# Splitting weights and attention rows earlier in a two-layer decoder trunk

### What does this kernel compute?

```python
D_MODEL, SEQ, MEM_LEN, MEM_HEADS, MEM_HEAD_DIM = 1024, 512, 256, 4, 64
RNN_BLOCKS, RNN_BLOCK_DIM, DIFF_HEADS, DIFF_QK_DIM = 8, 96, 6, 64
for i in range(2):                       # layer 0: recurrence, layer 1: differential attention
    hn = rmsnorm(h, norm_mix_g[i])
    kv = (mem_n @ w_mem_kv[i]).reshape(B, MEM_LEN, 2, MEM_HEADS, MEM_HEAD_DIM)
    if i == 0:
        u_x, u_g, q_mem = jnp.split(hn @ w_in_a[0], [768, 1536], axis=-1)
        tok = rglru_mixer(u_x, u_g, ...)             # conv, two gates, scan, gelu: 8 blocks of 96
    else:
        q, k, v, q_mem = jnp.split(hn @ w_in_b[0], [768, 1536, 2304], axis=-1)
        tok = diff_attention(q, k, v, ...)           # softmax(0) - lambda * softmax(1), then rmsnorm
    mo = memory_attention(q_mem, kv[:, :, 0], kv[:, :, 1])
    h = h + jnp.concatenate([tok, mo], axis=-1) @ w_out[i]
    h = h + hier_moe(rmsnorm(h, norm_ffn_g[i]), ...)  # 16 experts, top 2 inside the top group
out = rmsnorm(h, final_norm_g)
```

### What was edited?

`high` of OUTA moves on ScalarE from behind the recurrence into its next to last step, and VectorE's `low` of OUTA into the recurrence's loop. GpSimd takes the low part of the first pair of `cat` in both layers, under a semaphore of its own, and the low part of OUTA+1 ahead of the end of memory attention. In layer 1 ScalarE's `high` of OUTB+1 and OUTB+2 move to steps 15 and 21, GpSimd's `low` of OUTB+1 to behind step 20's weights, and TensorE takes the values of step i-3 ahead of the turn of step i-2.

```diff
+            def low_cat(L):
+                pair = slice(0, 2)
+                pool.wait_ge(cat_high, 1 + CAT_PAIRS * L)
+                pool.tensor_tensor(cat_lo[:, pair, :], cat[:, pair, :], cat_hi[:, pair, :].bitcast(F32),
+                                  ALU.subtract).then_inc(cat_low0, 1)
...
             for c in range(RB):
                 put_chunk(c)
+            low(OUTA + 1)
+            low_cat(0)
             pool.wait_ge(m_oev, MS)
-            for n in range(1, 4):
-                low(OUTA + n)
+            low(OUTA + 2)
+            low(OUTA + 3)
...
                 weights(i)
                 if i % HEADS == 3 and i > HEADS:
                     subnorm(i // HEADS - 1)
+                if i == 3 * HEADS + 2:
+                    low(OUTB + 1)
+            low_cat(1)
             pool.wait_ge(d_oev, N)
-            for n in range(1, 4):
-                low(OUTB + n)
+            low(OUTB + 2)
+            low(OUTB + 3)
...
                     if c >= 1:
                         second(c - 1)
-                    if c + 2 < RB:
+                    if c + 1 < RB:
                         high(INA + c + RING)
                 second(RB - 1)
-                for n in (OUTA, OUTA + 1):
-                    high(n)
+                high(INA + RB - 1 + RING)
...
+                    if i == 2 * HEADS + 3:
+                        high(OUTB + 1)
+                    if i == 3 * HEADS + 3:
+                        high(OUTB + 2)
...
                 high_cat(1, CAT_PAIRS - 1)
-                for n in range(1, 3):
-                    high(OUTB + n)
...
-                    if 1 <= c and INA + RING + c - 1 < OUTA:
+                    if 1 <= c and INA + RING + c - 1 <= OUTA:
                         low(INA + RING + c - 1)
...
             def low_cats(L):
-                for j in range(CAT_PAIRS):
+                for j in range(1, CAT_PAIRS):
...
             recurrence()
-            low(OUTA)
             memory_attention(0)
...
-                    pe.wait_ge(cat_lows, j // 2 + 1 + CAT_PAIRS * L)
+                    if j < 2:
+                        pe.wait_ge(cat_low0, 1 + L)
+                    else:
+                        pe.wait_ge(cat_lows, j // 2 + (CAT_PAIRS - 1) * L)
...
+                    if i >= 3:
+                        values(i - 3)
                     if 2 <= i <= n + 1:
                         turn(i - 2)
-                    if i >= 3:
-                        values(i - 3)
```

More of the change, by code:

```diff
@@ L294, in build @@
         unit_used, unit_hi, unit_lo = sem("unit_used"), sem("unit_hi"), sem("unit_lo")
-        rows_hi, rows_lo, cat_high, cat_lows = sem("rows_hi"), sem("rows_lo"), sem("cat_high"), sem("cat_lows")
+        rows_hi, rows_lo, cat_high, cat_low0, cat_lows = sem("rows_hi"), sem("rows_lo"), sem("cat_high"), sem("cat_low0"), sem("cat_lows")
         up_full = [[sem(f"up_full{s}{h}") for h in range(2)] for s in range(SLOTS)]
@@ L1723, in output @@
                 unit(n0 + 3)
-                pe.wait_ge(cat_lows, CAT_PAIRS * (L + 1))
+                pe.wait_ge(cat_lows, (CAT_PAIRS - 1) * (L + 1))
                 for t in range(NT):
```

### Where does the old version spend its time?

The page is one execution under the profiler, slowest core; times in us unless marked ns, Lnnn a source line. Parts: engine busy times, 40 slices in busy tenths (PEclk is TensorE's granted clock), DMA queues, the critical chain, the costliest instruction groups (busy, mean ns, idle before and its releaser), DMA issues.

```text
span 964.9 us, 10402 instructions
## 1 busy us (share of the span) xinstructions
PE 825.6 (86%) x3928; PEld 603.3 (63%) x3928; DVE 435.7 (45%) x650; ACT 470.7 (49%) x694; POOL 401.9 (42%) x258
## 2 busy tenths in 40 slices
PE   4899998899389999997699998867898499999970
PEld 3666665578267676665577896555676366776740
DVE  1667787723455554424600003745233545454416
ACT  4446767723156566533522224856633155665621
POOL 2410000260146766631324343775650347677532
PEclk9899999899699999999599999976999599999995
DMA  8222236011759999867125222000014469999826
GB/s 294 88 79 72 101 104 235 23 44 60 274 193 337 354 375 356 340 220 303 68 88 218 88 88 87 1 1 1 23 44 160 178 268 337 363 365 366 306 80 258
DMA packets 35667, 174.58 MB, mean 181 GB/s; under 512 B 8320, under 2 KB 10016, under 8 KB 19360
## 3 DMA queue, kind: packets, MB, share of 16 engines
q1 hardware_dynamic: 23600, 152.10, 42.5%
q0 software_dynamic: 9984, 19.13, 5.7%
q10 hardware_dynamic: 2032, 2.67, 0.8%
HBM read 164.82 MB, written 24.25 MB: 196 GB/s over the span
## 4 chain that ended last, share of the span: by engine, by line
PE 70%; ACT 7%; DVE 7%; POOL 5%; DMA 5%; issue 4%; SPq 0%; DVEq 0%; POOLq 0%; ACTq 0%; PEldq 0%
PE ps L1522 35%; PE ps L1800 19%; PE ps L1708 7%; DMA ring<-in_units 3%; PE ps L1762 3%; POOL ring_low L499 1%; PE ps L1535 1%; ACT ring_high L713 1%; DMA xs_all<-xs_rows,small 1%; PE ps L1910 1%; POOL hnT_low L505 1%; PE ps L1919 1%; PE ps L1776 1%; DMA arena<-expert_rows 1%; POOL hnT L595 1%
## 5 line engine op out<-in xcount | busy, mean ns | idle before, releaser
L499 POOL TENSOR_TENSOR ring_low<-ring,ring_high 128x2048 fp32r<-128x2048 f32 (+1 forms) x17 | 76.6, 4513 | 114.5 <-ACT ring_high L713 90.7
L1522 PE MATMUL ps<-expw,hnT 128*128 128x512 f32 x256 | 115.3, 593 | 0.6 <-ACT hnT L948 0.6
L1522 PE MATMUL ps<-expw_low,ring_high 128*96 128x512 f32 (+1 forms) x256 | 105.1, 410 | 7.5 <-issue 3.7
L1522 PE MATMUL ps<-expw_low,ring_low 128*96 128x512 f32 (+1 forms) x256 | 100.6, 393 | 0.0
L1522 PE MATMUL ps<-hnT_low,ring_high 128*96 128x512 f32 (+1 forms) x256 | 100.5, 392 | 0.0
L713 ACT ACTIVATE ring_high<-ring 128x2048 fp32r<-128x2048 f32 (+1 forms) x27 | 47.9, 1784 | 84.5 <-DMA ring<-in_units 84.5
L1800 PE MATMUL ps<-ring_high,arena_low 128*128 128x512 f32 x240 | 80.8, 405 | 2.8 <-DVE arena_low L1318 2.8
L537 POOL TENSOR_TENSOR expw_low<-expw,arena_low 128x2048 fp32r<-128x2048 f32 x12 | 61.8, 5153 | 37.2 <-ACT arena_low L693 37.2
L1522 PEld LDWEIGHTS ps<-expw,hnT 128*128 128x128 f32 x256 | 46.3, 190 | 47.4 <-issue 47.2
L1800 PE MATMUL ps<-expw_low,arena_low 128*128 128x512 f32 x176 | 70.7, 402 | 0.0
L1800 PE MATMUL ps<-arena_low 128*128 128x512 f32 x192 | 65.4, 413 | 4.7 <-DVE arena_low L1318 4.7
(11 more groups left out here) (270 smaller groups left out, 1886.6 us busy)
## 6 DMA issues: line engine op xcount, KB each, us to landing
expw<-in_experts SPq DMA_DIRECT2D x76, 1024.0 KB, 9.7
ring<-in_units SPq DMA_DIRECT2D x31, 1024.0 KB, 4.8
ring<-in_experts SPq DMA_DIRECT2D x20, 1024.0 KB, 9.6
arena<-expert_rows SPq DMA_DIRECT2D x16, 512.0 KB, 7.2
xs_rows<-arena SPq DMA_DIRECT2D x8, 512.0 KB, 12.0
h<-in_x SPq DMA_DIRECT2D x4, 512.0 KB, 10.3
out<-xs_all SPq DMA_DIRECT2D x4, 512.0 KB, 2.6
bias_rows<-hnT ACTq DMA_DIRECT2D x6, 192.0 KB, 6.2
```

What stands on the lines that cost most here:

```text
L499: pool.tensor_tensor(part(ring_lo, n), part(ring, n), part(ring_hi, n).bitcast(F32), ALU.subtract).then_inc(unit_lo, 1)
L1522: ins = mm(dst, lhsT, rhs, start=(k == 0), stop=(k == len(pairs) - 1))
```

### How fast was the old version?

| | |
|---|---|
| median of 3 runs | 966.92 us (966.59 to 967.6) |
| profiled execution, its own time | 966.59 us |
| its span | 964.9 us |
| busy: PE / DVE / ACT / POOL | 825.6 / 435.7 / 470.7 / 401.9 us |
| memory attention of layer 0 | 164.9 to 187.5 us |
| output projection of layer 0 | 187.5 to 236.2 us |
| steps of layer 1's attention after step 21's weights | 660.0 to 687.4 us |
| output projection of layer 1 | 687.4 to 736.0 us |
| PE's wait for ACT's two stores of the memory queries in layer 0 | 3.4 us |
| PE's waits for POOL's ring_low in each output projection | 0.7 us |

### What was predicted before the run?

The prediction took the output projections as TensorE-bound and layer 1's attention as a loop of waits for weights. Its terms, -0.8 + 3.3 + 0.6 - 2.4 = +0.7 us, gave 967.6 us, range 963.3 to 971.5.

### Did it help?

The kernel now needs 0.65% more time.

The changed kernel takes 972.88 us (median of 4 runs, 972.8 to 974.09) where the kernel before takes 966.8 (966.59 to 967.6). The ratio is 1.0065, with a 95% interval of 1.0053 to 1.0078. That is slower by 5.1 to 7.5 us, outside the predicted range. The profiled execution took 971.43 us, its span 969.7.

What follows compares the result with a forecast made beforehand.

Steps and rivals of the forecast that it cites:

- gain forecast for TensorE's new order: Layer 1's attention: values ahead of the turn fill some waits for weights, regaining an estimated 2.4 us.
- GpSimd's moved work: Both layers: memory attention sharing perhaps 0.4 us, low part at step 20 3.3 us, first pair in layer 1 0.6 us.
- The output projections gain nothing: Both output projections: TensorE-bound, only 0.7 us of waiting in each; the last unit's 4.63 us split stays, no gain.
- Layer 0's early high gains 1.8 us less 0.6: Layer 0's recurrence: one high part leaves the chain, saving 1.8 us; a late unit delays the last block about 0.6 us.
- VectorE shares memory attention with GpSimd's longer split: Layer 0's memory attention: VectorE sharing it with GpSimd's longer split costs perhaps 0.4 us.
- layer 0's sum: Layer 0: 1.8 us saved, less about 0.6 and perhaps 0.4 us, a net gain of 0.8 us.
- The low part at step 20: Layer 1's attention: GpSimd's 4.63 us split between two steps' weights, with 1.3 us of slack, loses 3.3 us.
- GpSimd's first pair holds the projection of layer 1 back: Layer 1's output projection: the pair's low part ends behind the last attention step, a delay of 0.6 us.
- ScalarE's two highs cost nothing: Layer 1's attention: ScalarE's two high parts fall where it waits anyway; no cost entered in the sum.

### Why was the prediction wrong?

The prediction was 967.6 us in a range of 963.3 to 971.5, as a sum of +0.7 us. Measured are +6.1 us, at 972.88. The step that failed is the gain forecast for TensorE's new order: 2.4 us were to come back by it, and alone it made the kernel some 1.2 us slower. GpSimd's moved work, which makes the loss, was forecast at 4.3 us (0.4, 3.3 and 0.6) and cost some 6.2.

**The main cause of the loss.** GpSimd's long operations were moved into stages in which GpSimd and VectorE are both needed, and some of VectorE's operations stand still while they run. With everything that the change gave GpSimd put back and all its other parts left in, the kernel ran at 1.0001 times the kernel before (0.9987 to 1.0015), where the full change ran at 1.0065. So GpSimd's part is worth 6.2 us, with an uncertainty of about 2. The other parts together, from which 3.6 us of gain were forecast (1.2 and 2.4), gained nothing that can be measured: these two differences, 1.9 and some 3.6 us, are the miss. GpSimd's part divides so:

- In layer 0, the low parts of OUTA+1 and of the first pair cost 2.2 us (the layer's half of the change with them 0.9996, without them 0.9973). Two of VectorE's products take 3.03 and 1.83 us instead of 0.69, so it stands still for 2.34 and 1.14 us. GpSimd has no other work there, so the stop is the cost.
- In layer 1, the low part of OUTB+1 behind step 20, with ScalarE's two highs, costs 3.6 us when added to the kernel before (1.0037), and taking that low part out of the full change gives back 2.5. VectorE's operation on six columns goes from 0.17 to 4.33 us. Here GpSimd's own next weights are held up as well, and the two were not separated: in the trace GpSimd waits 0.96 us for VectorE when its own operation is over.
- The first pair in layer 1 is what remains, some 1.5 us with an uncertainty of about 2: with only the low part of OUTB+1 taken out of the full change the kernel ran at 1.0039, with all of GpSimd's part taken out at 1.0001, and 2.2 of these 3.7 us are layer 0's.

The Trainium skill, page "SBUF — State Buffer", section "Who interferes with whom", says that VectorE and GpSimd share a port pair as an exclusive lock: a VectorE operation with two SBUF inputs, or one in a 2-port mode such as `tensor_scalar` can enter, is fully blocked while a GpSimd operation that reads SBUF has it. The traces agree on both kinds: the product with two SBUF inputs ended 0.56 us after GpSimd's, and the `tensor_scalar` of six columns 0.03 us after it (659.12 + 4.50 = 663.62, and 659.32 + 4.33 = 663.65). The same section has it that a reduction never contends; the reduction out of PSUM kept its 0.69 us in the middle of GpSimd's 4.51.

**The steps of the prediction, one by one.**

- *The output projections gain nothing, since the last unit loads only once the first is used.* Right. The 48 products still take 11.16 to 11.19 us, and the last split 4.63 us behind them.
- *Layer 0's early high gains 1.8 us less 0.6, about 1.2.* The direction was right, the size too small. Alone, these moves made the kernel 2.6 us faster (0.9973, interval 1.5 to 3.8 us faster).
- *VectorE shares memory attention with GpSimd's longer split, perhaps 0.4 us.* Far too small: with the first pair, which was not counted here, it cost 2.2 us. Each of two products stood still until GpSimd's operation was over. That layer 0's sum came out, 0.8 us of gain predicted and 0.9996 measured for its half of the change, is luck: the two errors cancelled.
- *The low part at step 20 costs 3.3 us after 1.3 us of slack.* The size was about right: 3.6 us when added to the kernel before (with ScalarE's highs), 2.5 when taken out of the change. The mechanism was read too narrowly, as a delay of GpSimd's own weights; VectorE stands still as well, so the maxima of the next steps are late too.
- *GpSimd's first pair holds the projection of layer 1 back by 0.6 us.* TensorE waits 0.5 us for it in the trace of the change. Its price in time was not measured by itself; the difference of two runs above leaves some 1.5 us, with an uncertainty of about 2.
- *ScalarE's two highs cost nothing.* Not shown. The early work of OUTA (-2.6 us) and the new order (+1.2) add up to 1.4 us of gain, but both together with the two highs ran at 1.0001, so some 1.5 us may be the highs' price, within an uncertainty of about 2. TensorE's waits for ScalarE's stores of the values were 10.0 us with the new order alone and 11.4 with the highs moved too.
- *Values ahead of the turn win back 2.4 us.* This is the step that failed, and it carries most of the miss. The new order alone made the kernel 1.2 us slower (1.0013, interval 1.0000 to 1.0025), so the term was off by 3.6 us. What was read from the profile, 8.9 us of waits for GpSimd's weights that the values could fill, was half of it: those waits fell to 0.3 us in the changed kernel, but 13.3 us of waits for ScalarE's stores of the values stand in their place (10.0 us with the new order alone). With the new order in the 24 steps of differential attention alone the kernel was 1.2 us faster (0.9988, interval 0.9975 to 1.0000). So what little it gains there it loses in the 8 steps of memory attention, where values and turn both depend on ScalarE: the last of them take 2.2 us each instead of 1.7.

With the measured terms, -2.6 + 2.2 in layer 0 and +3.6 + 1.2 + 0.5 in layer 1, the sum is +4.9 us (the halves by themselves give -0.4 + 5.1 = 4.7). The 1.2 to 1.4 us that are left are no more than the uncertainty of the terms, about 1.2 us for each that was timed; whether they are real stays open. So does the price of ScalarE's highs and that of layer 1's first pair, which no run changed alone.

**What is no cause.** In the profiled executions 2.58 of the 4.8 us of difference lie in layer 0's experts, which the change doesn't touch: the clock was at its lower level for longer. What decides on it is not shown. The stage was long (289.96 to 290.24 us) in the one profile of each of the five kernels with OUTA's early work, but also (290.20) in one whose layer 0 is that of before; in the four others, the kernel before among them (287.63), it was short. So a link to that early work can't be ruled out, but the stage doesn't explain the loss. With layer 1's half of the change alone the stage was short (287.64) and the kernel 5.1 us slower; with layer 0's half alone (290.10, ratio 0.9996), and with all but GpSimd's part (289.96, ratio 1.0001), it was long and the kernel no slower. Two profiles alone would have named the wrong cause for half of the difference.

### What carries over to other kernels?

Before a long GpSimd operation goes into "idle" time of GpSimd, look at what VectorE does there: each of its operations with two SBUF inputs, and even a `tensor_scalar` on six columns, may stop until GpSimd is done, and so may the whole chain behind it. Put back behind the stage, and the pair on VectorE (1.23 us undisturbed, 2.35 on GpSimd), the same work cost nothing that the kernel's time shows (ratio 1.0001). And when one engine's work is reordered to fill a wait, ask what the work that goes first waits for itself; where the answer changes in the course of a loop, as it seems to here in the last 8 steps, the order can change with it.

### What did the runs show that was not expected?

- A stopped engine shows as busy. VectorE's stops are in the profile as durations (3.03 us for a product of 0.69, 4.33 us for six columns) and in no row of waits; only the mean per form, 1272 ns against 692, or the timeline gives them away.
- The attention of layer 1, untouched, took 103.62 us in the trace of before and 100.72 in that of layer 0's half alone; the granted clock was 0.77 over its last 27 us in the first and 0.88 over its last 24 us in the second. One profile per kernel can't settle 3 us here.
